# A hybrid decoder layer on eight cores: the order of the first weight chunks and of x's loads

## What was changed

The first four chunks are now K's first group over all tokens, with no own chunk between them, and the piece of xT of each is queued right ahead of its weights. vecs goes first on SyncE's queue, and the constants of ScalarE's queue come later. The natural x (x_own, in two halves, and four tiles) is queued ahead of the fifth chunk, each tile in a buffer of its own, and the small tables ahead of the sixth. In K's second group own chunks come in pairs; the 24 own chunks end at the same place as before. All squares of x are taken in one go; the spread of the roots, the preparations and the turns of q move to other places of the list, and GpSimd sends K out before it rotates q.

```diff
-OWN_BEFORE = [0] + [1] * 12 + [0, 1, 1, 1] * 4 + [0, 0, 0]
+OWN_BEFORE = [0] * 4 + [1, 2, 2, 2] + [1] * 8 + [1, 0, 1, 1] * 2 + [1, 0, 1, 0, 1, 0, 0, 0]
...
-for _g in range(NG):
-    put_after(later_than("K", _g, 2 - _g), ("qT", _g))
+put_after(end_of("Qa", 0) + 2, ("qT", 0))
+put_after(end_of("Qa", 1) + 4, ("qT", 1))
...
+    x_nat = [fa_flat, fb_flat, x_third[:, :], early[:, NTRIG + 4 * DK:NTRIG + 4 * DK + D]]
...
-        columns_in(0)
+        sync.dma_start(vecs[:, :], a["vecs"]).then_inc(flag("vecs_in"), 16)
         for c in range(C_END):
-            if c in (1, 2, 3):
+            if c < IN_CHUNKS:
                 columns_in(c)
-            if c == 3:
-                sync.dma_start(x_own, a["x_mine"]).then_inc(flag("x_own_in"), 16)
-            if c in (3, 4, 5):
-
-                for t in {3: (0, 1), 4: (2,), 5: (3,)}[c]:
-                    if t >= 2:
-                        sync.wait_ge(flag("x_squared_in"), t - 1)
-                    sync.dma_start(x_nat[t % 2], a["x_win"][t * P:(t + 1) * P, :]).then_inc(flag(f"x_in{t}"), 16)
-                if c == 3:
-                    sync.dma_start(trig_in, a["trig"]).then_inc(flag("small_in"), 16)
...
+            if c == 4:
+
+                for part in (slice(0, OWN), slice(OWN, M)):
+                    sync.dma_start(x_own[part, :], a["x_mine"][part, :]).then_inc(flag("x_own_in"), 16)
+                for t in range(TILES):
+                    sync.dma_start(x_nat[t], a["x_win"][t * P:(t + 1) * P, :]).then_inc(flag(f"x_in{t}"), 16)
+            if c == 5:
+                sync.dma_start(trig_in, a["trig"]).then_inc(flag("small_in"), 16)
...
-        act.dma_start(const[:, 0:FEW], a["consts"][:, 0:FEW]).then_inc(flag("const_in"), 16)
-        act.dma_start(vecs[:, :], a["vecs"]).then_inc(flag("vecs_in"), 16)
+        act.wait_ge(flag("ones_ready"), 1)
+        func(st(ST_LAM + 6), st(ST_LAM + 7), ACT.Copy)
...
         high(1)
+        act.dma_start(const[:, 0:FEW], a["consts"][:, 0:FEW]).then_inc(flag("const_in"), 16)
         columns_high(2)
...
+                    if (name, g) == ("K", 0):
+                        act.wait_ge(flag("x_root"), 1)
...
             if c == 1:
-                act.wait_ge(flag("x_own_in"), 16)
+                act.wait_ge(flag("x_own_in"), 32)
...
-            if c in (1, 2):
-                window_squares(2 * c - 2)
-                window_squares(2 * c - 1)
-            if c == 2:
+                for t in range(TILES):
+                    window_squares(t)
                 act.wait_ge(flag("x_squared_in"), TILES)
                 act.wait_ge(flag("x_own_squared"), 1)
                 inverse_root(ST_X, TILES + 1, D, P, "x_root")
-            if c == 3:
+            if c == 5:
                 act.wait_ge(flag("lam_sums"), 2)
...
-            if c == 2:
+            if c == 3:
 
                 dve.wait_ge(flag("x_root"), 1)
                 dve.tensor_copy(rep.rearrange("p (t d) -> p t d", t=TILES), spread(st(ST_X, TILES), P, TILES, P)).then_inc(flag("root_spread"), 1)
-            if c == 3:
+            if c == 5:
                 prepare()
-            elif c == 5:
+            elif c == 7:
                 prepare_more()
...
         for g in range(NG):
+            kv_out("K", g)
             pool.wait_ge(flag("q_root"), g + 1)
...
-            kv_out("K", g)
```

More of the change, by code:

```diff
@@ L332, in program @@
     gate_place = sb("gate_place", [P, 2 * KT * M], F32, mix_ctx)
+    at_score = words[mix_ctx]
     score = sb("score", [M, 2, KEYS], F32, mix_ctx)
@@ L351, in program @@
     decay_flat = decay[:, :, :].rearrange("p a b -> p (a b)")
-    x_nat = [fa_flat, fb_flat]
     x_own = pages[0:M, :, :].rearrange("p a b -> p (a b)")
@@ L415, in program @@
     late_ctx.close()
-    sb("before_xT", [P, at_tok], F32, first_ctx)
+    early = sb("early", [P, at_tok], F32, first_ctx)
     xT = sb("xT", [P, KT, ROWS_T], F32, first_ctx)
+    sb("before_score", [P, at_score - at_tok - KT * ROWS_T], F32, first_ctx)
+    x_third = sb("x_third", [P, D], F32, first_ctx)
     first_ctx.close()
+    x_nat = [fa_flat, fb_flat, x_third[:, :], early[:, NTRIG + 4 * DK:NTRIG + 4 * DK + D]]
     A = [ctx.enter_context(nc.psum_tensor(f"product{i}", [P, COLS], F32)) for i in range(BANKS + 1)]
@@ L503, in columns_in @@
             sync.dma_start(xT[:, part, :].rearrange("p k t -> p (k t)"), a["xT"][kc]).then_inc(flag(f"xT_in{kc}"), 16)
-        columns_in(0)
+        sync.dma_start(vecs[:, :], a["vecs"]).then_inc(flag("vecs_in"), 16)
         for c in range(C_END):
-            if c in (1, 2, 3):
+            if c < IN_CHUNKS:
                 columns_in(c)
-            if c == 3:
-                sync.dma_start(x_own, a["x_mine"]).then_inc(flag("x_own_in"), 16)
-            if c in (3, 4, 5):
-                for t in {3: (0, 1), 4: (2,), 5: (3,)}[c]:
-                    if t >= 2:
-                        sync.wait_ge(flag("x_squared_in"), t - 1)
-                    sync.dma_start(x_nat[t % 2], a["x_win"][t * P:(t + 1) * P, :]).then_inc(flag(f"x_in{t}"), 16)
-                if c == 3:
-                    sync.dma_start(trig_in, a["trig"]).then_inc(flag("small_in"), 16)
-                    sync.dma_start(rows[:, :], a["rows"].to_broadcast([P, NROWS])).then_inc(flag("small_in"), 16)
-                    sync.dma_start(lam_in, a["lam"].to_broadcast([P, 4 * DK])).then_inc(flag("small_in"), 16)
-                    sync.dma_start(pages_at[:, :], a["pages"].to_broadcast([P, PG])).then_inc(flag("small_in"), 16)
+            if c == 4:
[5 more added lines that the diff above has]
+                sync.dma_start(trig_in, a["trig"]).then_inc(flag("small_in"), 16)
+                sync.dma_start(rows[:, :], a["rows"].to_broadcast([P, NROWS])).then_inc(flag("small_in"), 16)
+                sync.dma_start(lam_in, a["lam"].to_broadcast([P, 4 * DK])).then_inc(flag("small_in"), 16)
+                sync.dma_start(pages_at[:, :], a["pages"].to_broadcast([P, PG])).then_inc(flag("small_in"), 16)
             if c == end_of("K", 0):
@@ L833, in full @@
             return B[b], b_free[b]
-        act.dma_start(const[:, 0:FEW], a["consts"][:, 0:FEW]).then_inc(flag("const_in"), 16)
-        act.dma_start(vecs[:, :], a["vecs"]).then_inc(flag("vecs_in"), 16)
+        act.wait_ge(flag("ones_ready"), 1)
+        func(st(ST_LAM + 6), st(ST_LAM + 7), ACT.Copy)
         def window_squares(t):
             act.wait_ge(flag(f"x_in{t}"), 16)
-            func(x_nat[t % 2], x_nat[t % 2], ACT.Square, accum_out=st(ST_X + t)).then_inc(flag("x_squared_in"), 1)
+            func(x_nat[t], x_nat[t], ACT.Square, accum_out=st(ST_X + t)).then_inc(flag("x_squared_in"), 1)
         def columns_high(kc):
@@ L1104, in _ @@
         ones = st(ST_LAM + 7)
-        dve.memset(ones, 1.0)
+        dve.memset(ones, 1.0).then_inc(flag("ones_ready"), 1)
         dve.memset(intra[:, :, :], 0.0)
```

## What the kernel has to compute

```python
h = rms_norm(x, norm_mix)                 # x: 512 prompt tokens + 8 samples, D_MODEL = 2048
z = h @ w_in                              # 2048 x 7168, float32
q_a, k_a, v_a, q_r, f_r, i_r, g_r = jnp.split(z, splits, axis=-1)   # 1024 columns each
q_a = rotary(rms_norm(q_a.reshape(B, L, H_ATT, 2, DK_ATT), q_gain), pos)
k_a = rotary(rms_norm(k_a.reshape(B, L, H_ATT, 2, DK_ATT), k_gain), pos)
o_att = rms_norm(attend(q_a, k_a, v_a, lam), att_gain) * (1.0 - lam_init)
o_rnn, rnn_state = hgrn2_recurrence(q_r, k_r, i_r, log_f, rnn_state0)
o_rnn = rms_norm(o_rnn, rnn_gain) * silu(g_r)
x = x + concat(o_att, o_rnn) @ w_out
x = x + conv_ffn(rms_norm(x, norm_ffn), ...)                         # w_gate, w_up, w_down, 5632 wide
x = x + sigmoid(rms_norm(x, norm_ple) @ w_ple_gate) * (p @ w_ple_proj)
```

## The kernel as it stood

| | |
|---|---|
| median of 3 runs | 1075.39 us (1074.19 to 1108.21) |
| the profiled execution: its time, its span | 1075.0 us, 1073.2 us |
| cores' spans | 1068.2 to 1073.2 us |
| PE busy | 996.9 us, 93% |
| DVE, ACT, POOL busy | 677.7, 614.8, 180.6 us |
| moved by DMA | 252.62 MB, mean 235 GB/s |

### Its profile

How to read it: one execution, slowest core, us unless ns; L and a number is a source line. 1 busy time by engine, 2 the same in 40 slices (tenths; PEclk the granted TensorE clock), 3 DMA queues, 4 the chain that set the end, 5 groups by cost and what they waited for, 6 DMA issues and landing times.

```text
span 1073.2 us, 11182 instructions; the slowest of 8 cores (1068.2 to 1073.2 us)
## 1 busy us (share of the span) xinstructions
PE 996.9 (93%) x4522; PEld 668.6 (62%) x4522; DVE 677.7 (63%) x600; ACT 614.8 (57%) x567; POOL 180.6 (17%) x137
## 2 busy tenths in 40 slices
PE   3759997999999999999999999998999999999997
PEld 2547775677677777777866565555555555666554
DVE  4324725458435485443336987877788877888876
ACT  4355444356422565324256787677777776776674
POOL 0000601000020000200020044444444443000000
PEclk9879998999999999999999999999999999999999
DMA  8684353232344224326698999999999999999992
GB/s 274 167 272 176 115 206 126 106 132 93 142 142 133 94 82 155 137 69 201 237 293 270 326 344 329 337 343 329 335 344 329 338 339 329 340 339 340 338 328 87
DMA packets 38219, 252.62 MB, mean 235 GB/s; under 512 B 5348, under 2 KB 6184, under 8 KB 8848
## 3 DMA queue, kind: packets, MB, share of 16 engines
q1 hardware_dynamic: 34488, 243.63, 67.7%
q0 software_dynamic: 3392, 8.05, 2.4%
q10 hardware_dynamic: 288, 0.22, 0.1%
HBM read 249.12 MB, written 2.81 MB: 235 GB/s over the span
## 4 chain that ended last, share of the span: by engine, by line
PE 54%; ACT 14%; POOL 12%; issue 11%; DMA 5%; DVE 3%; SPq 0%; ACTq 0%; POOLq 0%; DVEq 0%
PE product L693 18%; ACT w_hi L809 10%; PE product L694 7%; PE product L683 7%; PE product L679 7%; PE product L680 7%; DMA w_raw<-in_w_in 5%; POOL tap L1504 2%; POOL conv L1505 2%; POOL tap L1502 2%; PE scratch L578 2%; POOL tap L1501 2%; DVE w_lo L1087 2%; PE scratch L536 2%; ACT conv L809 1%
## 5 line engine op out<-in xcount | busy, mean ns | idle before, releaser
L1087 DVE TENSOR_TENSOR w_lo<-w_raw,w_hi 128x2048 fp32r<-128x2048 f32 (+1 forms) x99 | 226.4, 2295 | 206.4 <-ACT w_hi L809 205.3
L809 ACT ACTIVATE w_hi<-w_raw 128x2048 fp32r<-128x2048 f32 (+1 forms) x99 | 187.2, 1894 | 167.7 <-PE product L693 83.1
L1087 DVE TENSOR_TENSOR w_lo<-w_raw_window,w_hi 128x2048 fp32r<-128x2048 f32 x92 | 214.3, 2342 | 53.0 <-ACT w_hi L809 52.2
L809 ACT ACTIVATE w_hi<-w_raw_window 128x2048 fp32r<-128x2048 f32 x92 | 174.0, 1901 | 31.1 <-PE product L683 31.1
L693 PE MATMUL product<-w_hi,hT_hi 128*128 128x512 f32 x384 | 155.7, 405 | 30.1 <-ACT w_hi L809 30.1
L679 PE MATMUL product<-w_hi,h2T_hi 128*68 128x512 f32 x352 | 139.8, 397 | 14.7 <-ACT w_hi L809 14.7
L693 PE MATMUL product<-w_hi,hT_lo 128*128 128x512 f32 x384 | 153.4, 399 | 0.0
L680 PE MATMUL product<-w_hi,h2T_lo 128*68 128x512 f32 x352 | 138.6, 394 | 0.0
L693 PEld LDWEIGHTS product<-w_hi,hT_hi 128*128 128x128 f32 x384 | 73.7, 192 | 52.4 <-ACT w_hi L809 31.0
L683 PE MATMUL product<-w_lo,h2T_hi 128*68 128x512 f32 x352 | 96.7, 396 | 3.0 <-DVE w_lo L1087 3.0
L693 PE MATMUL product<-w_lo,hT_hi 128*128 128x512 f32 x384 | 93.2, 395 | 0.0
(11 more groups left out here) (228 smaller groups left out, 1381.5 us busy)
## 6 DMA issues: line engine op xcount, KB each, us to landing
w_raw<-in_w_in SPq DMA_DIRECT2D x54, 1024.0 KB, 5.1
w_raw_window<-in_w_gate SPq DMA_DIRECT2D x24, 1024.0 KB, 11.4
w_raw_window<-in_w_up SPq DMA_DIRECT2D x24, 1024.0 KB, 13.7
w_raw_window<-in_w_down SPq DMA_DIRECT2D x24, 1024.0 KB, 14.6
w_raw<-in_w_gate SPq DMA_DIRECT2D x12, 1024.0 KB, 11.5
w_raw<-in_w_up SPq DMA_DIRECT2D x12, 1024.0 KB, 13.0
w_raw<-in_w_down SPq DMA_DIRECT2D x12, 1024.0 KB, 14.3
w_raw_window<-in_w_out SPq DMA_DIRECT2D x10, 1024.0 KB, 9.5
```

What stands on the lines that cost most here:

```text
L809: return nc.scalar.activation(out, in_, f, **kw)
L1087: dve.tensor_tensor(flat(lo, c), flat(raw(c), c), flat(hi, c).bitcast(F32), ALU.subtract).then_inc(lo_ready, 1)
```

## Expected

TensorE was taken as bound by data up to the end of K's first group, later by work, then the weight stream. 24.5 - 4.6 - 1 - 2.6 - 2 + 4 = 18.3 us gained gave 1057 us, range 1049 to 1066.

## Measured

The edit hardly moved the run time (-0.44%).

| | before | after |
|---|---|---|
| median of 10 runs each | 1075.76 us | 1070.33 us |
| ratio of after to before | | 0.9956, 95% interval 0.9945 to 0.9967 |
| span of the profiled execution | 1073.2 us | 1067.6 us |
| cores' spans | 1068.2 to 1073.2 us | 1065.2 to 1067.6 us |

A forecast was written before the change was run, and what follows sets the result against it.

The forecast's parts named there:

- the sum of what is given back: After the early gain of 24.5 us: losses of 4.6, 1, 2.6 and 2 us, with 4 us regained.
- tight splits: Where own chunks come in pairs, tight splitting of their inputs was to cost perhaps 2 us more.
- The opening: Up to the end of K's first group: TensorE starts near 15, four window chunks end near 61, gaining 24.5 us.
- The 30.1 us of idle: Kernel before, K's first group: TensorE idles this long in three waits for high parts, 17.6 before its first product.
- The turn of the roots: Right behind the fourth chunk, TensorE idles 4.6 us: 1.90 + 2.29 us and a short copy of the roots.
- 1 for the clock: At the turn of the roots, perhaps 1 us more lost at a lower clock.
- The bank of Qa: Qa's second group follows its first at once and waits for ScalarE to empty one bank: 1.90 + 0.69 = 2.6 us.
- q's second group: Half of TensorE's 7.9 us wait for GpSimd's rotation of q's second group comes back, 4 us.
- The rest only moves earlier: The remaining kernel is bound by TensorE, then by the weight stream, and only moves earlier; no size of its own.

## Looking back

### Why the prediction was wrong

The main cause of the outcome: the first stage was won as forecast, and nearly all of it was given back between 61 and 210 us to four waits of TensorE on small tasks that the new order put in its way or left there, and to the slow products behind them. With all four taken away the kernel took 1047.74 us, 22.6 less than the 1070.33 of the change (0.9743 of before, 0.9726 to 0.9761), and with the turn of the roots alone moved it took 1059.17.

The step that failed is the sum of what is given back. Forecast were 4.6 + 1 + 2.6 + 2 = 10.2 us, and 4 regained; measured on the slowest core were 10.1 + 6.5 + 4.2 = 20.8, and nothing regained. Its worst terms are the 2 us for tight splits, where 6.5 stood for a wait that the prediction did not see, and the 4 us for q. Point by point:

- **The opening: right.** Forecast was a first product near 15 us and four window chunks done near 61, a lead of 24.5 us. Measured: a start at 13.5 to 15.0, the end at 59.7 to 62.0 on the eight cores, a lead of 22.6 in the mean. A chunk that took 13.87 us for the usual 11.15 in the kernel before was gone as well. (The 30.1 us of idle that the prediction read there leave out a fourth wait, 4.7 us before an own chunk; the lead was taken from the ends, so the sum does not use them.)
- **The turn of the roots: right in mechanism, too small.** TensorE turns x's inverse roots right behind K's first group, and VectorE copies them only after the low part of chunk 5. Forecast were 4.6 us of idle and 1 for the clock; on the profiled core it was 7.44 of idle. The 4.6 (a high part, a low part and a copy, all begun at the fourth chunk's end) took for granted that chunk 5 had landed by then. It landed at 63.9, the chunk ended at 61.2. With the small tables queued behind chunk 5 the wait was 4.8 us on seven of eight cores, so that part of it (about 2.7 us on the profiled core) was the loads'. The turn and the own chunk behind it then took 2.05 and 4.59 us for 1.05 and 2.93: 2.7 us where I had put 1. Together 10.1; moving the turn two chunks on gave 11.2 back, as with it the later waits had fewer slow products behind them.
- **Lambda's exponentials: not seen.** The prediction had "tight splits cost perhaps 2 more" and no named wait. ScalarE takes the exponentials of lambda, a scalar of the attention, from sums that VectorE prepares. The change moved VectorE's preparations to step 5, and with them ScalarE's wait for lambda's sums. In the kernel before the same wait of 3.86 us stood at step 3, while a window chunk of over 11 us ran; now TensorE has two own chunks of 2.9 us each in hand. ScalarE waited 3.86 us for VectorE, loaded a table for 1.28, and only then split the next window chunk. TensorE idled 3.9 us, and the chunk took 13.90 us for 11.3: 6.5 us. With the wait one step later the kernel took 1062.14 us, 8.2 less.
- **The bank of Qa: right, its clock left out.** The second group of Qa follows the first at once and waits until ScalarE, after a high part, has emptied their one bank. Forecast 2.6 us, measured 2.63 on every core. But the own chunk behind it took 4.51 us for 2.93, another 1.6. With the bank emptied first the wait was 0.8 and the chunk 3.0.
- **q's second group: wrong.** I expected half of the 7.9 us for which TensorE waited for GpSimd's rotation of q back, 4 us; 7.1 stayed on every core, and slow products behind it as in the kernel before. GpSimd now sends K out first, so it waited 41.1 us in all, until VectorE had rotated K at 179.4, and began on q at 180.8, when TensorE had been ready for a microsecond (179.8). For half of the wait K's rotation had to end about 3 us earlier than it did, but VectorE came to it only after a low part (ended 172.5) whose high part stood behind two table loads on ScalarE. With q rotated first the kernel took 1065.82 us, 4.5 less (6.7 in the mean of the cores).
- **The rest only moves earlier: right.** From F's fourth window chunk on (about 210 us) it is 859.8 us before and 857.8 after on the slowest cores.

With the measured terms: 22.6 - 10.1 - 6.5 - 4.2, and nothing for q instead of + 4, is 1.8 us. The profiled core kept 2.5 at F's fourth chunk and the mean of the cores 4.3, in part because the first wait was shorter on half of them (5.8 to 6.3 us).

Each of the four waits of the changed kernel was followed by products at a lower clock. Behind the wait of 7.4 the granted clock was 0.59 from 68 to 75 us, and 1.00 in the 11 us after that (columns: stretch, length, busy PE, PEld, DVE, ACT, POOL, clock, DMA share, GB/s):

```profile
68.00:75.00 7.00, 6.36 (x21) 4.51 (x22) 0.50 (x2) 0.75 (x2) 0.00 (x0) 0.59 0.45 160
75.00:86.00 11.00, 11.00 (x49) 8.90 (x48) 6.78 (x3) 6.84 (x6) 0.00 (x0) 1.00 0.27 96
```

The first is mostly the lower of the two levels, 1.2 GHz of 2.4: the products came 0.43 us apart where they come 0.23 apart. The Trainium skill (TensorE: Matmul & The Clock Gate, "What's actually happening") says that the clock is gated by how busy the engine has been of late, and that activity releases the throttle. The trace agrees, and so does the run without the lambda wait, where the same chunk took 11.33 us.

### What to carry to other kernels

When chunks are reordered, walk the helpers' in-order lists again: a task that was free behind a long chunk stalls the array behind two short ones, and a wait that an engine makes for another's housekeeping stands in front of the next weights it must split. Price each wait of TensorE as idle time and the slow products after it; here 3.9 us of idle cost 6.5, and 2.6 cost 4.2. These prices are not separate: with the first wait gone, the same 2.6 us cost only 2.7 on six of eight cores. After such a change compare the same piece of work at two or three places of the trace, since a gain of 22.6 us at 61 us and one of 4.3 at 210 say at once where to look.

### What the hardware showed beyond that

- The length of a wait alone did not tell whether slow products followed. In the changed kernel a wait of 2.63 us was followed by an own chunk of 4.4 to 4.6 us for 2.93 on every core; with the turn of the roots moved, the same wait of 2.63 us was followed by one of 3.0 us on six cores and of 4.5 on two. A window chunk took 11.34 us behind a wait of 1.2 us (roots moved) and 12.90 behind one of 2.1 us (all four waits gone).
- GpSimd and VectorE slow each other when both multiply tensors from SBUF: with q rotated before K is sent out, four products of GpSimd took 6.89 us beside VectorE, and 2.75 alone in the changed kernel; one of VectorE's took 1.76 beside GpSimd and 1.22 alone. The Trainium skill (SBUF — State Buffer, "SBUF: two separate sides") has the two engines share one pair of ports under an exclusive lock, where an operation of VectorE with two inputs in SBUF meets one of GpSimd that reads SBUF. The numbers agree with taking turns. K's rotation ended 2.5 us later for it, and TensorE then waited 1.8 us for K.
